# Two of eight u units moved behind the keys, a longer warm-up, the last slabs in halves

## The chip, the cores and the metric

The kernel runs on the 8 cores of one Trainium2 chip. Every core works on its own part of the tokens and the cores exchange nothing. The time is that of the slowest core, in microseconds (us) measured on the device. Cores 0 to 3 are one die, cores 4 to 7 the other.

## The reference, cut to what matters

One trunk layer is computed for a prompt of 512 positions and for eight sequences that decode one position each against 4096 cached positions. All numbers are fp32.

```python
z = rmsnorm(h, g_mix) @ w_in                       # 2048 x 5120
z_q, z_k, z_v, z_u, z_g = split(z)                 # five parts, 8 column blocks of 128 each
lam = exp(sum(lam_q1*lam_k1)) - exp(sum(lam_q2*lam_k2)) + lam_init
o   = rmsnorm(softmax(s1) v - lam*softmax(s2) v)   # differential attention, 8 heads, distance bias
u   = gelu(z_u); gv = rmsnorm(gelu(z_g), g_v)
sg  = u * (tril(W_s) @ gv + b)                     # per group, in chunks of 128 positions
h   = h + concat(o, sg) @ w_out
h   = h + square(relu(rmsnorm(h) @ w_up)) @ w_down
h   = h + (p @ W_p) * sigmoid(rmsnorm(h) @ W_g)
y   = rmsnorm(h, g_final)
```

## The kernel before

Each core owns 64 prompt positions and one decoding sequence (65 tokens). It projects q, u, k, v and v_g for what it needs, scores its decoding query against 32 gathered pages of cached keys (the page table says which), weighs 32 pages of cached values, and takes its 65 tokens through the wide matrices (w_out, w_up, w_down, w_ple_gate).

**Slabs.** All weights come as slabs of 1 MB (128 partitions x 2048 fp32), issued one by one by SyncE (SP) in the order in which TensorE (PE) uses them: 8 for q, 8 for u, 8 for k, 8 for v_g (called GV), 4 of x for the sums, 8 for v, and 160 of the wide matrices. Four slots hold the first 28: `weight_slot` 0, 1, 2 and `weight_slot_mix`. SP issues a slab when its slot's last holder has been used up. Two more slots, `weight_slot_keys` and `weight_slot_sums`, lie where the split inputs of the keys lie, and are free when all keys are done; the slots for the first wide slabs lie where the pages are and are free when the last value pages have been weighed. Four loads of the remaining tokens, `x_rest` (770 KB each), go between the slabs: behind slabs 4, 7, 10 and 13.

**The order on PE.** 14 warming matmuls (L925) while the first loads are under way; 8 units of q and 8 of u (L811, 16 matmuls of 129 columns each, one slab each); the sums of squares of the remaining tokens (L847, L948); the keys of 8 heads (L829), each 96 matmuls in three fp32r products over a split slab and split inputs, followed from the second head on by the scores of the head before (L858) and from the third on by the turning of the weights of the head two before (L866), which needs `mix_w` of VectorE (DVE, L1636); 8 units of GV, in whose first steps scores, weights and the softmax maximum of the pages (L797, from `mx_part`, L1668) stand; 16 sums over the keys (L887) with one pair of value pages each (L908); 8 units of v; then the wide pieces (L1096), two to a slab.

**What feeds it.** A key slab or a wide slab is used in two pieces. ScalarE (ACT) makes the high part of a piece (L1177, L1330) and DVE the low part (L1580, L1846). `x_rest` is squared by ACT (L1163), summed by GpSimd (POOL, L743, L756), scaled by DVE (L1518), and split by ACT (L1167) and DVE (L1491). POOL fetches the pages by indirect DMA (L722) once the sums of squares and the last u unit but one are done. DVE scores a page in two instructions (L1655, L1657); for every second page from the fourth on POOL does the first of the two (L734). `PAGES_IN_HEAD` says how many pages DVE scores in each head of keys. DVE also takes q and u out of PSUM (L1510, L1514), the keys (L1610, L1611) and GV (L1728).

The order on every engine is the order in which the code is written. Engines wait for each other through counting semaphores.

Of the kernel before, what the change touches and what calls it, by code (L numbers as in the profile page):

```python
# [27 lines left out]
P = 128  # L28
# [4 lines left out]
G = 8  # L33
# [7 lines left out]
TC = TO + OWN  # L41
# [27 lines left out]
K0 = U0 + G  # L69
GV0 = K0 + H  # L70
# [18 lines left out]
SLOTS_OF_UNITS = [0, 1, 2, SLOT_MIX] * 7  # L89
SLOTS_OF_UNITS += [SLOT_KEYS, SLOT_SUMS, 0, 1, 2] * 3 + [SLOT_KEYS]  # L90
# [89 lines left out]
E_K = E_U + G  # L180
E_GV = E_K + H
# [8 lines left out]
REST_BEHIND = (4, 7, 10, 13)  # L190

WARM = 14


def last_group(slab):

    if slab < X0:
        return slab
    if slab < V0:
        return E_X + SLAB_K * (slab - X0) + SLAB_K - 1  # L200
    return E_V + slab - V0

# [72 lines left out]
PAGES_IN_HEAD = (2, 4, 4, 4, 4, 4, 4, 6)  # L275
# [9 lines left out]
def banks_of(group):  # L285
    if E_K <= group < E_GV:
        return (0, 1) if (group - E_K) % 2 == 0 else (2, 3)
    return (group % ACC_BANKS,)

# [33 lines left out]
def build_layer(nc, t_in, t_out):  # L323
    with ExitStack() as ctx:
# [163 lines left out]
        slab_in = [sem(f"slab_in{s}") for s in range(SLOTS)]  # L488
        group_done = sem("group_done")
# [59 lines left out]
        def slab_source(s):  # L549
# [3 lines left out]
            if s < K0:  # L553
                return t_in["w_in"][3 * H + s - U0]
            if s < GV0:
                return t_in["w_in"][H + s - K0]
# [40 lines left out]
        def _(sp):  # L597
            def slab(s):
# [4 lines left out]
                elif K0 <= held < GV0:  # L603
# [8 lines left out]
                elif slot_of(s) in (SLOT_KEYS, SLOT_SUMS):  # L612

                    sp.wait_ge(group_done, E_GV)
# [14 lines left out]
                sp.dma_start(slot[slot_of(s)][:, :], slab_source(s)).then_inc(slab_in[slot_of(s)], 16)  # L629
# [153 lines left out]
        def _(pe):  # L783
# [155 lines left out]
            for g in range(G):  # L939
# [4 lines left out]
            pe.wait_ge(rest_summed, 1)  # L944
            pe.wait_ge(ss_root, 1)
            sum_squares(ps_s, TC, T)
            for c in range(SEQ // P):
                ins = pe.matmul(ps_s[:, KEY_SUMS + c:KEY_SUMS + c + 1], sumsq[:, 1 + c * P:1 + (c + 1) * P],  # L948
                                ones[:, 0:1], start=True, stop=True)
            ins.then_inc(ss_done, 1)  # L950
# [7 lines left out]
            for g in range(G):  # L958
                unit(GV0 + g, E_GV + g, chunk_cols, TC)
                if g == 0:  # L960
                    scores(H - 1)
                if g == 1:
                    turn_weights(H - 2)
                if g == 3:
                    turn_weights(H - 1)
                if g == 1:
                    turn_max()
                if g == 2:
# [1126 lines left out]
```

## Time and profile before

| | |
|---|---|
| time, median of 3 (lowest to highest) | 812.94 us (811.48 to 814.27) |
| the profiled execution | 812.64 us |
| its span, slowest core (core 6) | 810.8 us |
| spans of the eight cores | 802.8 to 810.8 us |
| busy share PE / DVE / ACT / POOL | 96% / 73% / 54% / 19% |
| moved by DMA | 256.89 MB, 317 GB/s on average |

The span goes from a core's first to its last instruction. Busy time of PE is modelled and counts matmuls that follow each other without a gap, so 96% says that PE hardly stood still, not that it was at its peak.

### The profile page before, as it was taken

The page shows a single profiled execution, that of the slowest core. Times are in us where ns is not written, and L with a number is a line of the kernel's source. Part 1 is how long each engine was busy: PE and PEld are TensorE (multiplying, and loading weights), DVE is VectorE, ACT ScalarE, POOL GpSimd, SP SyncE. Part 2 cuts the span into 40 slices and gives each one's busy share as a digit, 9 for nine tenths or more (in the row PEclk, how much of TensorE's full clock was granted, in tenths as well). Part 3 has the DMA queues.
Part 4 walks back from the last instruction along what each step waited for, and adds up shares of the span by engine and source line. Part 5 has one row for each costly group of instructions (what it writes and reads, how often), then busy time and mean ns, then how long its engine had stood idle before and what let it go on. Part 6 is the DMA issues. An engine that isn't in the chain of part 4 may idle for free.

```text
span 810.8 us, 10910 instructions; the slowest of 8 cores (802.8 to 810.8 us)
## 1 busy us (share of the span) xinstructions
PE 776.5 (96%) x4343; PEld 537.7 (66%) x4343; DVE 589.1 (73%) x682; ACT 436.8 (54%) x532; POOL 154.9 (19%) x127
## 2 busy tenths in 40 slices
PE   7999999999999999999999899999999999999995
PEld 7999989999856697565555445555545555554553
DVE  3476689894433336999888678888778787777796
ACT  2434122202412123788887668876667676666775
POOL 2155567682155100000011010110000000000000
PEclk9999999999999999999999999999999999999998
DMA  8999987889999999999999999999999999999991
GB/s 271 332 319 340 304 261 236 265 254 321 338 327 311 299 322 323 332 342 344 342 330 340 343 341 346 328 345 337 348 337 341 338 339 344 341 339 330 343 332 48
DMA packets 41020, 256.89 MB, mean 317 GB/s; under 512 B 4947, under 2 KB 5075, under 8 KB 14536
## 3 DMA queue, kind: packets, MB, share of 16 engines
q1 hardware_dynamic: 31274, 221.81, 81.2%
q0 software_dynamic: 9472, 33.99, 13.4%
q8 instruction: 34, 0.56, 0.3%
q10 hardware_dynamic: 224, 0.40, 0.2%
q14 instruction: 16, 0.13, 0.1%
HBM read 255.11 MB, written 1.07 MB: 316 GB/s over the span
## 4 chain that ended last, share of the span: by engine, by line
PE 47%; DMA 30%; DVE 7%; ACT 3%; issue 2%; POOL 1%; DVEq 0%; ACTq 0%; POOLq 0%
PE acc L1096 22%; DMA weight_slot<-wide 20%; DMA weight_slot_sums<-wide 9%; PE acc L811 7%; PE acc L829 7%; PE acc L887 6%; DVE w_lo L1846 3%; PE ps_on L908 2%; ACT w_hi L1330 2%; DVE w_lo_more L1846 1%; PE ps_t L866 1%; DMA page<-cache_k,rows 1%; DVE s_raw L1657 1%; PE ps_s L858 1%; POOL page L734 1%
## 5 line engine op out<-in xcount | busy, mean ns | idle before, releaser
L1846 DVE TENSOR_TENSOR w_lo<-weight_slot,w_hi 128x1024 fp32r<-128x1024 f32 x95 | 114.0, 1221 | 30.1 <-ACT w_hi L1330 29.3
L1330 ACT ACTIVATE w_hi<-weight_slot 128x1024 fp32r<-128x1024 f32 x95 | 98.9, 1057 | 51.6 <-DMA weight_slot<-wide 36.9
L1096 PE MATMUL acc<-w_hi,in_hi 128*65 128x512 f32 x288 | 114.9, 399 | 6.4 <-DVE w_lo L1846 5.3
L1096 PE MATMUL acc<-w_hi,in_lo 128*65 128x512 f32 x288 | 114.1, 396 | 0.0
L1096 PE MATMUL acc<-w_lo,in_hi 128*65 128x512 f32 x288 | 113.7, 395 | 0.0
L1096 PE MATMUL acc<-w_hi,hid_hi 128*65 128x512 f32 x192 | 78.6, 409 | 8.1 <-DVE w_lo L1846 7.6
L1096 PE MATMUL acc<-w_hi,hid_lo 128*65 128x512 f32 x192 | 75.6, 394 | 0.0
L1096 PE MATMUL acc<-w_lo,hid_hi 128*65 128x512 f32 x192 | 75.6, 394 | 0.0
L778 POOL TENSOR_TENSOR relu_sq<-relu 65x512 f32<-65x512 f32 x16 | 20.0, 1249 | 270.8 <-ACT relu L1424 270.8
L811 PE MATMUL acc<-x_chunk,weight_slot 128*128 128x129 f32 x544 | 64.1, 278 | 5.4 <-DMA weight_slot<-w_in 5.4
L811 PEld LDWEIGHTS acc<-x_chunk,weight_slot 128*128 128x128 f32 x544 | 63.0, 194 | 6.7 <-DVE x_chunk L1497 4.1
L1096 PEld LDWEIGHTS acc<-w_hi,in_hi 128*65 128x65 f32 x288 | 39.4, 137 | 37.0 <-DVE w_lo L1846 9.0
L1846 DVE TENSOR_TENSOR w_lo<-weight_slot_pages,w_hi 128x1024 fp32r<-128x1024 f32 x47 | 56.4, 1221 | 8.1 <-ACT w_hi L1330 7.6
L1096 PEld LDWEIGHTS acc<-w_hi,in_lo 128*65 128x65 f32 x288 | 39.2, 136 | 27.6 <-issue 0.4
L1330 ACT ACTIVATE w_hi<-weight_slot_pages 128x1024 fp32r<-128x1024 f32 x47 | 48.8, 1055 | 15.8 <-DMA weight_slot_pages<-wide 12.0
L1096 PEld LDWEIGHTS acc<-w_lo,in_hi 128*65 128x65 f32 x288 | 39.3, 136 | 24.4 <-issue 0.6
L829 PE MATMUL acc<-x_hi,w_hi 128*128 128x258 f32 (+1 forms) x256 | 52.4, 286 | 0.0
L829 PE MATMUL acc<-x_lo,w_hi 128*128 128x258 f32 (+1 forms) x256 | 51.6, 283 | 0.0
L829 PE MATMUL acc<-x_hi,w_lo 128*128 128x258 f32 (+1 forms) x256 | 51.5, 282 | 0.0
L1096 PEld LDWEIGHTS acc<-w_hi,hid_hi 128*65 128x65 f32 x192 | 26.0, 135 | 38.1 <-DVE w_lo L1846 18.0
L1846 DVE TENSOR_TENSOR w_lo<-weight_slot_dead,w_hi 128x1024 fp32r<-128x1024 f32 x33 | 39.7, 1222 | 12.8 <-ACT w_hi L1330 12.3
L1330 ACT ACTIVATE w_hi<-weight_slot_dead 128x1024 fp32r<-128x1024 f32 x33 | 34.5, 1061 | 20.2 <-DMA weight_slot_dead<-wide 16.2
(306 smaller groups left out, 1579.0 us busy)
## 6 DMA issues: line engine op xcount, KB each, us to landing
weight_slot<-wide SPq DMA_DIRECT2D x63, 1024.0 KB, 17.7
weight_slot_pages<-wide SPq DMA_DIRECT2D x31, 1024.0 KB, 16.8
weight_slot<-w_in SPq DMA_DIRECT2D x28, 1024.0 KB, 10.5
weight_slot_dead<-wide SPq DMA_DIRECT2D x22, 1024.0 KB, 17.8
weight_slot_sums<-wide SPq DMA_DIRECT2D x21, 1024.0 KB
weight_slot_keys<-wide SPq DMA_DIRECT2D x21, 1024.0 KB
weight_slot_mix<-w_in SPq DMA_DIRECT2D x7, 1024.0 KB
x_rest<-x_rest SPq DMA_DIRECT2D x4, 770.0 KB, 12.2
```

Of the source, the lines that this page charges most:

```text
L734: pool.tensor_tensor(keys_in, keys_in, q_all[:, :], ALU.mult).then_inc(k_times_pool, 1)
L778: pool.tensor_tensor(relu_sq[:, j % 2, :], relu[:, j % 2, :], relu[:, j % 2, :], ALU.mult).then_inc(relu_squared, 1)
L811: ins = pe.matmul(acc[:, bank, 0:cols], w[:, k, :], moving(k), start=(k == 0), stop=(k == KT - 1))
L829: ins = pe.matmul(acc[:, bank, 0:b - a], w[:, m % W_RING, at], x[:, k, a:b], start=(k == 0 and w is w_hi and x is x_hi), stop=(k == KT - 1 ...
L858: pe.matmul(ps_s[:, :], qd[:, h, :], k_t[:, h % 2, 1:TK], start=True, stop=True).then_inc(s_done, 1)
L866: ins = pe.matmul(ps_t[:, c * P:(c + 1) * P], pr[:, h % 2, c * P:(c + 1) * P], mix_w[:, h % 2, :], start=True, stop=True)
L887: ins = pe.matmul(acc[:, bank, :], x[:, n % X_RING, c, at:at + P], w[:, c, :], start=(c == 0 and x is xk_hi and w is wt_hi), stop=(c == SE ...
L908: ins = pe.matmul(ps_n[TILE * j:TILE * (j + 1), :], probs[:, g:g + 2, :].rearrange("p g c -> p (g c)"), page_at(PAGE_V, page_j)[:, i * BAN ...
L1096: ins = pe.matmul(acc[0:TO, bank, :], x[:, t, :], w[:, k * BANK:(k + 1) * BANK], start=(m == FIRST_PIECE[e] and k == 0 and ins is None), s ...
L1330: act.activation(wide_hi(m), slot[slot_of(s)][:, at:at + PIECE], ACT.Copy).then_inc(whi_done, 1)
L1657: dve.tensor_reduce(s_raw[:, g, :], keys_in.rearrange("p (c d) -> p c d", d=HD), AX.X, ALU.add).then_inc(k_used, 1)
L1846: dve.tensor_tensor(wide_lo(m), slot[slot_of(s)][:, at:at + PIECE], wide_hi(m).bitcast(F32), ALU.subtract).then_inc(wlo_done, 1)
```

## The change

- Order: six u units (`U_FIRST`) stand ahead of the keys; the other two stand behind them, ahead of the GV units. Slabs, slots, PSUM banks and semaphore counts follow. The 10 units behind the keys are one loop (n = 0 to 9), and scores, weights and softmax steps hang on n as they hung on g.
- The sums of squares of the remaining tokens stand in the middle of the first head's keys instead of ahead of them.
- `x_rest` loads stand behind slabs 3, 6, 9 and 12.
- Warm-up: 38 matmuls instead of 14.
- Pages: 4 instead of 6 in the last head of keys; the last two pages are scored in step n = 0, ahead of the maximum.
- DVE and ACT orders around the start of the keys are rearranged; the second scaling of `x_rest` stands behind the last query.
- The last four wide slabs are loaded in two halves each, with a semaphore for the second half.
- The loads of `ws_t` and `b_row` are issued by ACT in GV step 5 instead of 3.

```diff
-K0 = U0 + G
-GV0 = K0 + H
+U_FIRST = 6
+K0 = U0 + U_FIRST
+U_REST0 = K0 + H
+GV0 = U_REST0 + G - U_FIRST
...
-SLOTS_OF_UNITS = [0, 1, 2, SLOT_MIX] * 7
-SLOTS_OF_UNITS += [SLOT_KEYS, SLOT_SUMS, 0, 1, 2] * 3 + [SLOT_KEYS]
+SLOTS_OF_UNITS = [0, 1, 2, SLOT_MIX] * 6 + [0, 1, SLOT_KEYS, SLOT_SUMS, 2, SLOT_MIX]
+SLOTS_OF_UNITS += [0, 1, SLOT_KEYS, SLOT_SUMS, 2] * 2 + [0, 1, SLOT_KEYS, SLOT_SUMS]
...
-REST_BEHIND = (4, 7, 10, 13)
-
-WARM = 14
+REST_BEHIND = (3, 6, 9, 12)
+
+WARM = 38
...
-PAGES_IN_HEAD = (2, 4, 4, 4, 4, 4, 4, 6)
+PAGES_IN_HEAD = (2, 4, 4, 4, 4, 4, 4, 4)
...
-                sp.dma_start(slot[slot_of(s)][:, :], slab_source(s)).then_inc(slab_in[slot_of(s)], 16)
+                if s < SLABS - HALVED:
+                    sp.dma_start(slot[slot_of(s)][:, :], slab_source(s)).then_inc(slab_in[slot_of(s)], 16)
+                else:
+
+                    sp.dma_start(slot[slot_of(s)][:, 0:PIECE], slab_source(s)[:, 0:PIECE]
+                                 ).then_inc(slab_in[slot_of(s)], 16)
+                    sp.dma_start(slot[slot_of(s)][:, PIECE:], slab_source(s)[:, PIECE:]
+                                 ).then_inc(second_in[s - SLABS + HALVED], 16)
...
+                    if h == 0 and k == HALF_K:
+                        sum_rest_squares()
...
-            for g in range(G):
+            for g in range(U_FIRST):
                 unit(U0 + g, E_U + g, chunk_cols, TC)
...
-            for g in range(G):
-                unit(GV0 + g, E_GV + g, chunk_cols, TC)
-                if g == 0:
+            for n in range(G - U_FIRST + G):
+                if n < G - U_FIRST:
+                    unit(U_REST0 + n, E_U_REST + n, chunk_cols, TC)
+                else:
+                    g = n - (G - U_FIRST)
+                    unit(GV0 + g, E_GV + g, chunk_cols, TC)
+                if n == 0:
                     scores(H - 1)
-                if g == 1:
+                if n == 1:
                     turn_weights(H - 2)
-                if g == 3:
+                    turn_max()
+                if n == 2:
+                    spread_max()
+                if n == 3:
                     turn_weights(H - 1)
...
             rest_squares(3)
+            split_key_hi(0)
             rest_hi(3)
-            split_key_hi(0)
             split_key_hi(1)
+            split_key_hi(2)
             act.wait_ge(ss_done, 2)
...
-                if g == 0:
+                if n == 0:
+                    bias_and_max(H - 1)
                     score_pages(NPG)
                     softmax_max()
```

On PE, around the start of the keys, a row is a unit of u (16 matmuls from one slab, the slot's name at its end), the sums of squares (`ps_s`), or single key matmuls. Before:

```order
L811 MATMUL acc<-x_chunk,weight_slot_49 128x129 x16
L811 MATMUL acc<-x_chunk,weight_slot_50 128x129 x16
L811 MATMUL acc<-x_chunk,weight_slot_51 128x129 x16
L811 MATMUL acc<-x_chunk,weight_slot_mix 128x129 x16
L847 MATMUL ps_s<-sumsq,ones 128x385
L948 MATMUL ps_s<-ones,sumsq 128x1 x4
L829 MATMUL acc<-x_hi,w_hi 128x258
```

And now, at the same place:

```order
L833 MATMUL acc<-x_chunk,weight_slot_49 128x129 x16
L833 MATMUL acc<-x_chunk,weight_slot_50 128x129 x16
L853 MATMUL acc<-x_hi,w_hi 128x258
L853 MATMUL acc<-x_hi,w_hi 128x256
L853 MATMUL acc<-x_lo,w_hi 128x258
```

The keys follow the sixth u unit at once; the sums of squares have moved behind 48 key matmuls of the first head (8 of its 16 steps).

On SP, from the second slab on. Slots 49, 50, 51 are `weight_slot` 0, 1, 2. Before:

```order
L629 DMA weight_slot_50<-w_in 128x2048
L629 DMA weight_slot_51<-w_in 128x2048
L629 DMA weight_slot_mix<-w_in 128x2048
L629 DMA weight_slot_49<-w_in 128x2048
L632 DMA x_rest<-x_rest 128x1540
L629 DMA weight_slot_50<-w_in 128x2048
```

Now:

```order
L645 DMA weight_slot_50<-w_in 128x2048
L645 DMA weight_slot_51<-w_in 128x2048
L645 DMA weight_slot_mix<-w_in 128x2048
L654 DMA x_rest<-x_rest 128x1540
L645 DMA weight_slot_49<-w_in 128x2048
L645 DMA weight_slot_50<-w_in 128x2048
```

Each `x_rest` load has moved ahead of one slab; the same holds at the other three.

On DVE, in the first step behind the keys, from the taking out of the unit's result to the maximum over the pages. Before:

```order
L1728 TENSOR_TENSOR g_act<-acc,rstd 128x129
L1621 ISA sc,row_m<-ps_s,dist 128x512
L1621 ISA row_m 128x1
L1624 TENSOR_SCALAR row_n<-row_m 128x1
L1662 SCALAR_TENSOR_TENSOR probs<-s_raw,key_bias 128x512
L1668 TENSOR_REDUCE mx_part<-probs 128x16
```

Now:

```order
L1545 TENSOR_TENSOR u_act<-acc,rstd 128x65
L1650 ISA sc,row_m<-ps_s,dist 128x512
L1650 ISA row_m 128x1
L1653 TENSOR_SCALAR row_n<-row_m 128x1
L1684 TENSOR_TENSOR page<-page,ps_on 128x1024
L1686 TENSOR_REDUCE s_raw<-page 128x16 x2
L1691 SCALAR_TENSOR_TENSOR probs<-s_raw,key_bias 128x512
L1697 TENSOR_REDUCE mx_part<-probs 128x16
```

Three instructions, the scoring of the last two pages, have come between the last head's bias and the maximum.

## Rows read from the trace of the kernel before

**Rows 1.** Span and granted clock of the slowest core

```profile
core 6: 810.8 us, clock 0.993
```

**Rows 2.** Chain that ended last, core 6: start us, us, what

```profile
129.08 11.54 PE acc L829 x96
...
180.46 0.86 PE ps_s L858 x2
...
182.21 3.58 PE acc L811 x32
...
191.11 0.11 PE ps_on L797
```

**Rows 3.** The same chain in the wide stage

```profile
432.39 20.10 DMA weight_slot_sums<-wide
...
741.76 18.97 DMA weight_slot<-wide
...
773.98 28.00 PE acc L1096 x120
```

**Rows 4.** Windows: length, PE, PEld, DVE, ACT, POOL busy, clock, DMA share, GB/s

```profile
96.00:184.00 88.00, 86.25 (x687) 82.53 (x686) 78.39 (x105) 16.07 (x28) 65.12 (x45) 1.00 0.82 257
184.00:268.00 84.00, 84.00 (x541) 61.67 (x540) 35.22 (x62) 24.10 (x42) 32.14 (x28) 1.00 0.99 320
268.00:316.00 48.00, 47.55 (x372) 41.30 (x365) 17.03 (x60) 9.09 (x18) 0.00 (x0) 1.00 0.98 323
316.00:788.00 472.00, 455.23 (x1976) 257.20 (x1975) 391.00 (x368) 342.73 (x382) 19.99 (x16) 1.00 1.00 339
```

**Rows 5.** Timeline of PE before the keys: start, us, instructions, idle before

```profile
67.64 3.81 PE L811 MATMUL acc<-x_chunk,weight_slot 128*128 128x129 f32 x32 [1.49 <-DMA weight_slot<-w_in]
...
74.86 0.81 PE L847 MATMUL ps_s<-sumsq,ones 128*128 128x385 f32 x2
...
76.32 0.49 PE L829 MATMUL acc<-x_hi,w_hi 128*128 128x258 f32 x2
```

**Rows 6.** Timeline of ACT and POOL before the keys

```profile
65.07 1.49 ACT L1163 ACTIVATE x_sq<-x_rest 128x1540 f32<-128x1540 f32 x1 [7.49 <-DMA x_rest<-x_rest]
...
73.81 2.00 ACT L1177 ACTIVATE w_hi<-weight_slot 128x1024 fp32r<-128x1024 f32 x2 [3.93 <-DMA weight_slot<-w_in]
...
75.44 1.58 POOL L722 DMA_INDIRECT page<-cache_k,rows  x1 [0.84 <-issue]
```

**Rows 7.** Timeline of DVE, first heads of keys, and the wait of PE for it

```profile
77.31 2.55 DVE L1587 RECIPROCAL rstd<-rstd 128x385 f32<-128x385 f32 x1
...
81.67 0.36 DVE L1599 TENSOR_SCALAR lam_sel<-ident,lam 64x64 f32<-64x64 f32 x1
86.94 1.22 DVE L1655 TENSOR_TENSOR page<-page,ps_on 128x1024 f32<-128x1024 f32 x1 [4.92 <-issue]
...
114.64 1.16 PE L866 MATMUL ps_t<-mix_w,pr 128*128 128x128 f32 x8 [1.75 <-DVE mix_w L1636]
```

**Rows 8.** Timeline of DVE in the last head and behind the keys

```profile
170.84 1.21 DVE L1655 TENSOR_TENSOR page<-page,ps_on 128x1024 f32<-128x1024 f32 x1
...
174.34 1.21 DVE L1655 TENSOR_TENSOR page<-page,ps_on 128x1024 f32<-128x1024 f32 x1
...
187.96 0.68 DVE L1662 SCALAR_TENSOR_TENSOR probs<-s_raw,key_bias 128x512 f32<-128x512 f32 x1
188.67 1.03 DVE L1668 TENSOR_REDUCE mx_part<-probs 128x16 f32<-128x512 f32 x1
```

**Rows 9.** Timeline of SP: first wide slabs, in the pages' place

```profile
268.61 4.31 SPq L629 DMA_DIRECT2D weight_slot_pages<-wide  x2
```

**Rows 10.** Start of PE, timeline, and a window (columns as in rows 4)

```profile
1.01 6.33 PE L925 MATMUL ps_on<-ones 128*128 128x128 f32 x28 [1.01 <-POOL ones L690]
11.21 8.74 PE L811 MATMUL acc<-x_chunk,weight_slot 128*128 128x129 f32 x64 [3.86 <-DMA weight_slot<-w_in]
...
13.00:14.00 1.00, 1.00 (x7) 1.00 (x6) 1.00 (x1) 0.00 (x0) 0.00 (x0) 0.50 1.34 320
```

More of the change, by code:

```diff
@@ L179 @@
 E_Q, E_U = 0, H
-E_K = E_U + G
-E_GV = E_K + H
+E_K = E_U + U_FIRST
+E_U_REST = E_K + H
+E_GV = E_U_REST + G - U_FIRST
 E_X = E_GV + G
@@ L201, in last_group @@
     return E_V + slab - V0
+HALVED = 4
 OUT, UP, DOWN, GATE = "out", "up", "down", "gate"
@@ L285, in banks_of, with up_group @@
 def banks_of(group):
-    if E_K <= group < E_GV:
+    if E_K <= group < E_U_REST:
         return (0, 1) if (group - E_K) % 2 == 0 else (2, 3)
+    if group >= E_U_REST:
+        return ((group - E_U_REST) % ACC_BANKS,)
     return (group % ACC_BANKS,)
+def up_group(g):
+    return E_U + g if g < U_FIRST else E_U_REST + g - U_FIRST
 def previous_user(group):
@@ L488, in build_layer @@
         slab_in = [sem(f"slab_in{s}") for s in range(SLOTS)]
+        second_in = [sem(f"second_in{i}") for i in range(HALVED)]
         group_done = sem("group_done")
@@ L554, in slab_source @@
                 return t_in["w_in"][3 * H + s - U0]
+            if s < U_REST0:
+                return t_in["w_in"][H + s - K0]
             if s < GV0:
-                return t_in["w_in"][H + s - K0]
+                return t_in["w_in"][3 * H + U_FIRST + s - U_REST0]
             if s < X0:
@@ L942, in _, with sum_rest_squares @@
                     spread_query()
[L944 to L950, printed above, removed]
+            def sum_rest_squares():
+                pe.wait_ge(rest_summed, 1)
+                pe.wait_ge(ss_root, 1)
+                sum_squares(ps_s, TC, T)
+                for c in range(SEQ // P):
+                    ins = pe.matmul(ps_s[:, KEY_SUMS + c:KEY_SUMS + c + 1], sumsq[:, 1 + c * P:1 + (c + 1) * P],
+                                    ones[:, 0:1], start=True, stop=True)
+                ins.then_inc(ss_done, 1)
             for h in range(H):
@@ L1316, in split_hi @@
                 s = OUT0 + m // PIECES_PER_SLAB
-                act.wait_ge(slab_in[slot_of(s)], landed(s))
+                if s >= SLABS - HALVED and m % PIECES_PER_SLAB:
+                    act.wait_ge(second_in[s - SLABS + HALVED], 16)
+                else:
+                    act.wait_ge(slab_in[slot_of(s)], landed(s))
                 if m < W_PLACES:
@@ L1581, in split_key_lo @@
                                   w_hi[:, m % W_RING, :].bitcast(F32), ALU.subtract).then_inc(wlo_done, 1)
+            scale_rest(3)
+            up_gates(4)
             split_key_lo(0)
+            up_gates(5)
+            rest_lo(3)
             split_key_lo(1)
-            up_gates(7)
+            chunk_lo(3)
+            split_key_lo(2)
             dve.wait_ge(ss_root, 3)
@@ L1732, in _ @@
             join(H - 2)
-            for g in range(G):
-                gate_inputs(g)
-                if g == 0:
-                    bias_and_max(H - 1)
-                if g == 1:
-                    weights_out(H - 2)
-                if g == 2:
-                    join(H - 1)
-                if g == 3:
-                    weights_out(H - 1)
-                if g < 0:
-                    score_pages(2)
-                if g == 0:
+            for n in range(G - U_FIRST + G):
+                g = n - (G - U_FIRST)
+                if g < 0:
+                    up_gates(U_FIRST + n)
+                else:
+                    gate_inputs(g)
+                if n == 0:
+                    bias_and_max(H - 1)
                     score_pages(NPG)
                     softmax_max()
-                if g == 1:
+                if n == 1:
+                    weights_out(H - 2)
                     softmax_max_all()
-                if g == 2:
+                if n == 2:
+                    join(H - 1)
                     softmax_shift()
+                if n == 3:
+                    weights_out(H - 1)
                 if g == 5:
```

31 lines of the change are left out of this document (9 added, 22 removed).

## The prediction, made before the changed kernel ran

> **What bounds the kernel now.** I read the views in this order: the cores, the chain that ended last, windows of the stages, then the timelines of each engine around the places that the change touches.
>
> Core 6 is the slowest, at nearly full clock [rows 1]; the profiled run took 812.64 us, 1.84 more than its span, and lies 0.30 below the median of 812.94. I work on core 6 and add the difference found to 812.94.
>
> The chain has two parts. From the fourth head of keys on it lies on PE almost without a break: a head starts at 129.08, the last head ends at 180.46, the units behind follow at 182.21 [rows 2], and the windows show PE busy 84.00 of 84.00 us from 184 to 268 [rows 4]. From 432 on the chain steps again and again onto a DMA that brings a wide slab, and it ends with 28.00 us of matmuls without a wait [rows 3]. In the long wide window DMA is busy all the time at 339 GB/s [rows 4]: a slab of 1.049 MB takes 3.09 us there. So the end is set by when the last wide slabs come, and they come one after another with no gap from the time that the first may be issued. The first wide slabs go where the pages lie; SP issues them at 268.61 [rows 9], when PE has weighed those pages for the last time (L908). That is the hinge: until then the end hangs on PE's place in its own order, behind it on a stream of fixed length. DMA also looks full from 184 to 268 (0.99), but there it moves what PE's pace lets go (value pages as PE frees them), and it was no more than 0.82 busy from 96 to 184 [rows 4]: with the total of bytes fixed, the time is that total plus DMA's gaps.
>
> Thus I ask of each edit: how much earlier or later does PE weigh the last pages?
>
> **Start of the keys.** Slabs come in fixed order. `x_rest` 3 landed at 65.07, the slab of the seventh u unit let PE go at 67.64 after a wait of 1.49, the first key slab let ACT go at 73.81 [rows 5, 6]: two slabs in 6.17 us, 3.09 each. With two u slabs gone from ahead of it, the first key slab takes the seventh u slab's place: 67.6 instead of 73.8. `x_rest` 3 changes places with the slab ahead of it: 65.07 - 3.09 = 62.0, and that slab, of the sixth u unit, comes at 65.1; PE runs it until 68.7 (3.6 us a unit, the chain's 3.58 [rows 2]). Behind the landing a high half takes half of 2.00 us on ACT [rows 6] and a low half about 1.2 on DVE, then one small taking out of PSUM: keys start at 67.6 + 1.05 + 1.2 + 0.3 = 70.2. Before it was 76.32 [rows 5]: 6.1 earlier. The `x_rest` work between (square 1.49, scaling, high, low) started 3 us earlier and is asked for only at steps 8 and 12 of the first head, 6 and 10 us after its start; it is hidden.
>
> **What that leaves at the end of the keys.** The first heads are not paced by PE but by DVE. It starts to score at 86.94, when page 0 is there, and 27.7 us later PE waits 1.75 us for `mix_w` [rows 7]. When does this chain start now? POOL fetches page 0 at 75.44, once `x_rest` 3 is summed [rows 6]; now 3.1 earlier, 72.3. It landed 11.5 later, behind three key slabs and beside a fourth; now one slab less lies ahead: about 81. But DVE must also have finished its preparations (reciprocals to `lam_sel`): these took from 77.31 to 82.03, with one split of 1.2 inside that now stands ahead [rows 7]: 3.5 us. They wait for the sums of squares, which were done at 76.3 and now come at step 8: 70.2 + 5.8 + 1.45 = 77.4 (the 1.45 from 74.86 to 76.32 [rows 5]). ACT's root and the pass to DVE took 1.0: start 78.4, end 81.9. So DVE's chain starts at 82.0 instead of 86.9, 4.9 earlier, and `mix_w` with it. PE comes to that wait at 6.1 - 1.45 = 4.7 earlier, so the stall stays near 1.75 and everything to the end of the keys lies 4.8 us earlier. Bounds: 3.1 (only as early as the fetch) and 6.4 (6.1 - 1.45 + all of 1.75: no stall left).
>
> **Behind the keys.** Two units more stand there: 2 x 3.58 = 7.16 us of PE [rows 2], on a PE that had no wait there [rows 4]. DVE has 4 instead of 6 pages in the last head; it took 3.50 us for two pages (170.84 to 174.34 [rows 8]), and its lateness there falls on no wait of PE either before or after. But the two pages now stand ahead of the maximum, in step 0. `mx_part` ended at 189.70 [rows 8] and PE turned it at 191.11 [rows 2], its first chance at about 190.95; with 3.50 us more it ends at 193.20, and PE, in order, stands 193.3 - 191.0 = 2.3 us. Queued behind it is the next unit and with it all of PE's order; the value pages for the two places are late by some us too, but the first pair is weighed 25 us later. Bounds: 0 if DVE finds the pages' time in the unit ahead, 3.5.
>
> Where GV slabs come from: four slabs are ahead when the keys end, before (GV 0 to 3) and now (the two u, GV 0 and 1), and two slots open with the last key in both. A unit of 3.6 us frees a slot for a slab of 3.1 us, so PE keeps being served; I cost this at nothing, at most 1 us if pages and slabs meet. `ws_t` and `b_row`, issued later, have over 15 us until PE asks for them.
>
> **The rest.** Warm-up: the 14 matmuls took 6.33 us; the first two units then took 8.74 us, partly at a granted clock of 0.50, that is 1.2 of 2.4 GHz, to which it fell while PE stood still from 7.3 to 11.2 [rows 10]. The third and later ones take 3.6 each, so 8.74 - 7.2 = 1.5 us are lost. 24 more matmuls cost at the first 14's rate 24 x 0.45 = 10.8 us, at the rate of a unit's (0.225) 5.4: PE is free for the first unit at 12.7 (or at worst 18), not 11.2, and saves the 1.5 behind it. Either way the next slabs and `x_rest` in the stream decide: PE waits for the seventh u unit's slab today [rows 5], and the first key slab's landing does not hang on it. I take 0; bounds -0.5 (nothing is ahead of the slabs for long) and +3 (18 us, not all made up). The Trainium skill, "TensorE: Matmul & The Clock Gate", section on HAM oscillation, says that a PE left idle falls back to the halved clock and should be kept busy. By that rule the sum would be 1.5 lower. The trace agrees on the fall (0.50), and I count it only as a rival below.
>
> Halves: the last four slabs' first pieces can be split up to 1.5 us sooner. PE had no wait in the last 28.00 us [rows 3], so there is nothing to win on this core; bounds 0 and -1.2.
>
> **Sum** to the weighing of the last pages, so to the end: -4.8 (keys) + 7.2 (two units) + 2.3 (maximum) + 0 + 0 = +4.7 us. That is 817.6. Cross-check by bytes: DMA's gap during the keys grows, since two slabs (6.2 us) and two value pages (3.1) leave a stretch that ends only 4.8 sooner: +4.5.
>
> **Rivals.**
> - A, the sum above: 817.6; its own range, by its bounds, 815.4 to 820.
> - B, half is given back: between 268 and 316 DMA moves 323 GB/s and behind it 339 [rows 4]; if that stretch has room, 48 x (1 - 323/339) = 2.3 us of the delay are made up: 815.3. For it: 0.98 busy. Against: the slots there are freed by the same PE.
> - C, faster: the end is set by the stalls, not by PE's sum of work. If DVE's chain and PE meet without a wait (keys 6.4 earlier), the maximum is hidden (0), the halves take 1.2 off the end, and above all the two units fall into time in which PE would otherwise have stood behind the keys waiting for slabs or ACT. It decides from 4.7 us of such standing on; with all 7.2 hidden the time is 812.9 - 4.8 + 2.3 = 810.4. Against: no idle time of PE from 184 to 268 [rows 4].
> - D, slower still: the first unit waits for the warm-up at the slow rate (+3) or the first page is late (keys only 3.1 earlier, +1.7): 820 to 822.
> - E, the warm start reaches the end: 817.6 - 1.5 = 816.1. It needs PE, not the slabs, to pace the q and u units.
> - That the change does nothing: the order is fixed by code, so it does what it says.
>
> **How the numbers follow.** A 0.55, B 0.13, C 0.15, D 0.08, E 0.09. A measurement of this kernel can tell about 0.3%, 2.4 us: below 810.5 or above 815.4. Slower takes A nearly whole (0.52), D, and 0.07 of E and B together: 0.67. Same gets most of B, the low ends of A and E and the upper part of C: 0.20. Faster is the rest of C and mishaps of my account: 0.13. Likeliest 817.6; eight in ten: 811.5 to 820.5, since C reaches below and D above.
>
> **What would show it.** Right: first key matmul near 70.2; page scoring from 82; PE's wait for `mix_w` still 1 to 2.5 us near 109; last key near 175.6; a new wait of about 2.3 us before the turning of the maximum; first wide slab into the pages' place at 273.3; DMA share during the keys lower than 0.82; no wait of PE in the last 28 us. Wrong: a first wide slab at or before 268.6 (then PE had room that I don't see), or one at 273 with an end that is not later, which would mean that the stream behind the hinge has slack. Most of the risk lies in the first page's landing and in that slack.

## The result, and the profile after

| | before | after |
|---|---|---|
| time, median | 811.70 us (10 runs) | 819.85 us (9 runs) |
| after / before | | 1.0090, 95% interval 1.0075 to 1.0105 |
| the profiled execution | 812.64 us | 820.61 us |
| spans of the eight cores | 802.8 to 810.8, mean 807.5 | 811.9 to 818.8, mean 815.2 |

The changed kernel is slower by 7.3 us (6.1 to 8.5). The prediction had 817.6 us and +4.7. Where the cores of a die showed a lower granted clock than the others, I leave those cores out here and below ("undisturbed" are the cores that stay), and where this left too few whole executions for a ratio, I compare means of the spans over the undisturbed cores of all executions: 806.95 us before and 814.38 after.

Spans and clocks of the cores after. Core 4 is now the slowest; I go on with core 6, whose rows of before are shown, and give means over the cores where they matter.

```profile
core 4: 818.8 us, clock 0.992
core 5: 817.5 us, clock 0.991
core 6: 814.0 us, clock 0.990
core 7: 814.2 us, clock 0.990
```

The hinge first, that is the time at which SyncE may issue the first wide slab. SyncE's timeline, core 6: this slab goes into the pages' place at 273.89, where [rows 9] had 268.61.

```profile
273.89 4.32 SPq L645 DMA_DIRECT2D weight_slot_pages<-wide  x2
```

It is 5.28 us later; over the eight cores the mean goes from 268.73 to 274.02, 5.29 later. So the place is as forecast and the size near it (4.7), and the other 2 us lie behind it. Now the steps that lead to it, core 6.

TensorE's timeline, from the start to the first key matmul (beside [rows 5, 10]), at the middle of the first head, at the turning of the first weights (beside [rows 7]) and behind the keys:

```profile
1.02 11.22 PE L949 MATMUL ps_on<-ones 128*128 128x128 f32 x76 [1.02 <-POOL ones L712]
12.08 7.31 PE L833 MATMUL acc<-x_chunk,weight_slot 128*128 128x129 f32 x64
...
51.68 3.81 PE L833 MATMUL acc<-x_chunk,weight_slot 128*128 128x129 f32 x32 [1.82 <-DMA weight_slot<-w_in]
...
60.62 7.44 PE L833 MATMUL acc<-x_chunk,weight_slot 128*128 128x129 f32 x64
69.86 0.51 PE L853 MATMUL acc<-x_hi,w_hi 128*128 128x258 f32 x2 [1.80 <-DVE u_act L1545]
...
77.23 0.81 PE L871 MATMUL ps_s<-sumsq,ones 128*128 128x385 f32 x2
77.88 0.95 PE L973 MATMUL ps_s<-ones,sumsq 128*128 128x1 f32 x8
...
110.74 1.16 PE L890 MATMUL ps_t<-mix_w,pr 128*128 128x128 f32 x8 [1.25 <-DVE mix_w L1665]
...
189.02 0.28 PE L819 MATMUL ps_on<-ident,mx_part 128*16 128x128 f32 x1 [1.79 <-DVE mx_part L1697]
```

The warm-up ends at 12.2 and the first two units take 7.31 us, not 8.74: at full clock. PE then stands for a slab at 51.68 and for VectorE at 69.86. The sums are at 77.23, the wait for `mix_w` is 1.25 us (1.75 was forecast; 1.25 to 1.28 on all eight cores), and ahead of the maximum's turning stands the forecast new wait, 1.79 us.

VectorE's timeline, at the start of page scoring (beside [rows 7]) and behind the keys (beside [rows 8]):

```profile
68.03 1.64 DVE L1605 TENSOR_TENSOR w_lo<-weight_slot,w_hi 128x1024 fp32r<-128x1024 f32 x1 [3.41 <-ACT w_hi L1204]
69.59 0.21 DVE L1545 TENSOR_TENSOR u_act<-acc,rstd 128x65 f32<-128x65 f32 x1
...
79.63 2.56 DVE L1617 RECIPROCAL rstd<-rstd 128x385 f32<-128x385 f32 x1 [5.28 <-ACT rstd_key L1176]
...
82.78 0.26 DVE L1628 TENSOR_SCALAR lam_sel<-ident,lam 64x64 f32<-64x64 f32 x1
83.07 1.22 DVE L1684 TENSOR_TENSOR page<-page,ps_on 128x1024 f32<-128x1024 f32 x1
84.33 1.22 DVE L1686 TENSOR_REDUCE s_raw<-page 128x16 f32<-128x1024 f32 x1
...
183.60 1.21 DVE L1684 TENSOR_TENSOR page<-page,ps_on 128x1024 f32<-128x1024 f32 x1
184.85 2.35 DVE L1686 TENSOR_REDUCE s_raw<-page 128x16 f32<-128x1024 f32 x2
187.23 0.69 DVE L1691 SCALAR_TENSOR_TENSOR probs<-s_raw,key_bias 128x512 f32<-128x512 f32 x1
187.96 1.01 DVE L1697 TENSOR_REDUCE mx_part<-probs 128x16 f32<-128x512 f32 x1
```

Scoring starts without an idle gap behind `lam_sel`, on all eight cores: the page was there, the preparations were last. Before, VectorE stood idle 1.55 to 5.84 us between `lam_sel` and the page. The preparations follow the reciprocals, which waited 5.28 us for ScalarE's roots and so for PE's sums.

Where each milestone lies in the two profiles, worked out from the timelines of all eight cores (means, us):

| | before | after | forecast move | move |
|---|---|---|---|---|
| first key matmul | 76.89 | 71.08 | -6.1 | -5.8 |
| start of the first page's reduction (L1657, L1686) | 87.91 | 84.42 | -4.9 | -3.5 |
| last key matmul ends | 180.53 | 176.67 | -4.8 | -3.9 |
| first wide slab into the pages' place | 268.73 | 274.02 | +4.7 | +5.3 |
| end of span | 807.50 | 815.19 | +4.7 | +7.7 |

One regularity in these timelines carries the explanation. From the start of the first page's reduction (called "the first page" from here on) to the end of the last head there are 92.25 us on every core after, within 0.02, and 92.21 to 92.27 on six cores before; the other two of before, 4 and 5, have 94.2 and 93.3 and only 102.5 and 103.1 from the first key matmul to the end. So at full clock either VectorE's scoring sets the pace in the heads (92.25 from the first page) or PE does (about 102.6 from the first key matmul, 102.1 to 103.4 on single cores), whichever is later. From the last key matmul to the first wide slab PE does work of a nearly fixed length: 88.15 us on seven cores before (88.63 on the eighth), 97.31 to 97.39 on all eight after.

Windows of core 6 (columns as in [rows 4]). The first line is the kernel before from 76 to 96, the others are the changed kernel, from 96 on in the stretches of [rows 4]:

```profile
76.00:96.00 20.00, 20.00 (x169) 20.00 (x169) 13.59 (x20) 6.39 (x9) 9.68 (x11) 1.00 1.00 321
...
76.00:96.00 20.00, 20.00 (x166) 19.73 (x165) 14.58 (x20) 5.33 (x8) 8.84 (x9) 1.00 0.87 271
96.00:184.00 88.00, 86.75 (x687) 82.55 (x687) 74.61 (x111) 17.42 (x32) 61.63 (x42) 1.00 0.83 252
184.00:268.00 84.00, 82.21 (x542) 62.30 (x541) 33.31 (x52) 20.38 (x35) 29.52 (x26) 1.00 0.97 314
268.00:316.00 48.00, 48.00 (x366) 40.43 (x366) 17.19 (x49) 10.03 (x19) 2.86 (x2) 1.00 0.97 318
```

From 96 to 184 DMA was 0.82 busy and is 0.83: its share did not fall there, against what I had written. It fell from 76 to 96, from 1.00 to 0.87, and DMA moves less data from 96 on, 252 instead of 257 GB/s, and at 184 to 268 and 268 to 316 too (314 for 320, 318 for 323). By those rates 88 x 5 + 84 x 6 + 48 x 5 = 1184 KB less come between 96 and 316 than before, 3.5 us at 339 GB/s; the rest of the delay is from ahead of 96, where the mean from the start is 307 GB/s for 315, 96 x 8 = 768 KB or 2.3 us.

The chain of waits at the end, core 4: DMA of wide slabs, then 28.00 us of matmuls without a wait, as [rows 3].

```profile
745.44 18.86 DMA weight_slot<-wide
...
782.13 28.00 PE acc L1123 x120
```

### The profile page after: what moved, and what is told of

The parts are those of the page before. It is cut to its first block, busy times and chain, and to the rows that moved or that the text cites. A ratio compares the mean times of both kernels' runs of the same rounds, so it can differ in the third digit from the quotient of the medians.

```text
span 818.8 us, 11010 instructions; the slowest of 8 cores (811.9 to 818.8 us)
## 1 busy us (share of the span) xinstructions
PE 784.5 (96%) x4391; PEld 543.0 (66%) x4391; DVE 587.4 (72%) x682; ACT 437.4 (53%) x532; POOL 150.8 (18%) x127
## 4 chain that ended last, share of the span: by engine, by line
PE 53%; DMA 31%; DVE 8%; ACT 3%; issue 2%; POOL 1%; SPq 0%; DVEq 0%; ACTq 0%; POOLq 0%
DMA weight_slot<-wide 24%; PE acc L1123 24%; PE acc L833 11%; PE acc L853 7%; PE acc L911 6%; DMA weight_slot<-w_in 5%; DVE w_lo L1874 3%; DMA weight_slot_pages<-wide 3%; PE ps_on L932 2%; ACT w_hi L1361 2%; DVE w_lo_more L1874 2%; DVE s_raw L1686 1%; PE ps_t L890 1%; DVE w_lo L1605 1%; PE ps_s L882 1%
## 5 line engine op out<-in xcount | busy, mean ns | idle before, releaser
L800 POOL TENSOR_TENSOR relu_sq<-relu 65x512 f32<-65x512 f32 x16 | 20.2, 1265 | 271.4 <-ACT relu L1455 271.4
L1361 ACT ACTIVATE w_hi<-weight_slot_pages 128x1024 fp32r<-128x1024 f32 x47 | 48.9, 1055 | 17.0 <-DMA weight_slot_pages<-wide 12.6
L1874 DVE TENSOR_TENSOR w_lo<-weight_slot_keys,w_hi 128x1024 fp32r<-128x1024 f32 x32 | 38.6, 1222 | 13.2 <-ACT w_hi L1361 12.8
```

The source lines that it names most:

```text
L800: pool.tensor_tensor(relu_sq[:, j % 2, :], relu[:, j % 2, :], relu[:, j % 2, :], ALU.mult).then_inc(relu_squared, 1)
L1361: act.activation(wide_hi(m), slot[slot_of(s)][:, at:at + PIECE], ACT.Copy).then_inc(whi_done, 1)
L1874: dve.tensor_tensor(wide_lo(m), slot[slot_of(s)][:, at:at + PIECE], wide_hi(m).bitcast(F32), ALU.subtract).then_inc(wlo_done, 1)
```

## The experiments

Each kernel was timed beside the kernel before, in three groups, each on another chip. Three dots in a code cut stand for lines left out.

### First group: parts taken out of the changed kernel

```diff
-U_FIRST = 6
+U_FIRST = 8
...
```

All eight u units stand ahead of the keys again; slots and VectorE's order follow. The rest of the change stays.

> The changed kernel with all eight u units ahead of the keys; the rest of the change stays. Theory (the sum of PE's in-order work up to the hinge): keys start near 75 instead of 69.9, the last head ends near 180.2, the maximum's stall of about 1.8 us stays, the first wide slab goes into the pages' place near 270.2 on core 6 (268.6 before, 273.9 after), and the time is 1.5 us above the kernel before, so some 5.5 us below the changed kernel: ratio to before 1.001 to 1.003. Rival (the two units cost nothing, the extra 7 us come from the other parts): ratio stays at 1.007 to 1.010.

Mean span 812.72, 5.8 above before (1.5 was expected) and 1.7 below the changed kernel. In the profile the time from the last key matmul to the first wide slab is 90.16 to 90.25 us on all six undisturbed cores, where the changed kernel has 97.31 to 97.39: the two units cost 7.15, exactly their work. The first key matmul comes on average 5.9 later than in the changed kernel (77.02, one core at 81.6 in it; 75 was expected), no earlier than before. PE still waits 1.79 us before it turns the maximum, so that wait is not of the moved units. The hinge is at 272.4 (271.5 without the late core), 2.8 to 3.7 above before: the sum for PE's order was right in kind, and the parts other than the two units cost more than the 1.5 expected. With as many units ahead as before and keys that start at the same time, this profile also shows where: the first page comes 12.92 to 12.96 us behind the first key matmul, before 8.4 to 12.6, so it comes 2.1 later (89.96 for 87.91) and the last key matmul 1.7 later (182.19); the wait for the maximum adds 2.0. This kernel's hinge alone does not make 5.8.

```diff
-HALVED = 4
+HALVED = 0
```


> The changed kernel with the last four slabs whole. Theory (halves cost and give nothing): hinge near 273.9, ratio to before 1.0075 to 1.0105 as with the change, within 0.5 us. Rival (halves slow the last slabs, which would be part of the 2 us that the measured time has beyond the sum of 4.7): ratio 1.006 to 1.007. Second rival (the halves hid something at the end): up to 1.2 us more, ratio 1.0105.

Mean span 814.85, 0.5 above the changed kernel, and the hinge at 274.3: no effect of the halves that these spans could tell.

```diff
-WARM = 38
+WARM = 14
```


> The changed kernel with 14 warm-up matmuls instead of 38. Theory (slabs pace PE up to the keys): PE starts its first unit at 11.2 instead of 12.1 and takes 1.5 us more for the first two, but the keys still start at 69.9 within 0.3 us and the ratio to before is the changed kernel's 1.009 within 0.0007. Rival (the warm start reaches the end): 1.5 us slower, ratio 1.011. Second rival (the later start of PE costs): 0.9 us faster, 1.008.

The first key matmul comes at 70.99 (71.08 after), the last ends at 176.38 (176.67), the hinge is at 273.74 (274.02). Up to the hinge the theory holds. The mean span, 812.62, is 1.8 us below the changed kernel's, from six executions; the profile shows no cause of it ahead of the hinge, and behind the hinge 538.7 us for 541.2. I tried the reverse on the kernel before in the second group.

```diff
-PAGES_IN_HEAD = (2, 4, 4, 4, 4, 4, 4, 4)
+PAGES_IN_HEAD = (2, 4, 4, 4, 4, 4, 4, 6)
```


> The changed kernel with six pages scored in the last head again, none ahead of the maximum. Theory: the wait of PE of 1.79 us before it turns the maximum is gone, the hinge comes 1.8 us earlier (272.1 on core 6), and the ratio to before falls by 0.0022 to about 1.007. Rival: DVE is late in the last head instead (it had 4.4 us of idle time from 174 to 182 and two pages take 3.5 to 4.9), PE waits elsewhere, for k_t, weights or the maximum, and the hinge stays within 0.5 us of 273.9.

From the last key matmul to the hinge 95.30 us on all four undisturbed cores instead of 97.3, hinge 272.0 instead of 274.0, mean span 812.95, 1.4 less. (The ratio over four whole executions is 1.0202, 1.0165 to 1.0240, but in three of them two or four cores had a granted clock of 0.96; the fourth took 823.47.) TensorE's timeline of core 2 has no wait at the maximum any more:

```profile
184.70 1.05 PE L890 MATMUL ps_t<-mix_w,pr 128*128 128x128 f32 x8
185.59 0.27 PE L819 MATMUL ps_on<-ident,mx_part 128*16 128x128 f32 x1
```

On those four cores the end of the last head stays 92.25 behind the first page: two more pages in the last head cost nothing. So 2.0 us of the 5.3 are the two pages ahead of the maximum, and they bought nothing.

### Second group: parts put into the kernel before

On this chip the mean granted clock was 0.93 to 0.97 on all cores in every profile, and the median of before was 832.9; ratios are less sharp, and there is no profile of before at this clock.

```diff
-PAGES_IN_HEAD = (2, 4, 4, 4, 4, 4, 4, 6)
+PAGES_IN_HEAD = (2, 4, 4, 4, 4, 4, 4, 4)
```


> The kernel before with four pages instead of six in the last head, so that the last two stand ahead of the maximum; nothing else. Theory: DVE ends the maximum's part 3.1 to 3.6 us later, PE stands 2.0 us ahead of its turning, and from the end of the last head to the first wide slab in the pages' place there are 90.15 us instead of 88.15; the time is 2.0 us longer, ratio 1.0025. Rival: the two pages were late in the last head too and nothing changes: 88.15, ratio 1.000.

Ratio 1.0032 (0.9979 to 1.0084), which takes in theory and rival. From the last key matmul to the turning of the maximum 12.44 us on all cores, where the other kernels on this chip had 10.5 on 19 of 24 cores and at most 11.2: 1.95 us, the theory's wait. The absolute times expected, 88.15 and 90.15, were for full clock and are not met here.

```diff
-WARM = 14
+WARM = 38
```


> The kernel before with 38 warm-up matmuls instead of 14; nothing else. Theory (slabs pace PE up to the keys): no change at the keys' start (75.2 to 78.3 over the cores) nor at the end: ratio 1.000 within 0.0007. Rival: the changed kernel's mean span over undisturbed cores fell by 1.8 us with 14 warm-up matmuls (814.4 to 812.6) although the first wide slab came at the same time; if that is real and not scatter, this kernel is 1.8 us slower than before, ratio 1.002.

Ratio 1.0014 (0.9983 to 1.0045). In the mean of its 12 executions it took 831.4 us, before 832.5 (29 executions, without six of 852 us and more), at a mean granted clock of 0.951 against 0.946. The rival's 1.8 us more are not seen, but its ratio of 1.002 lies inside the interval: this run does not decide.

```diff
-                sp.dma_start(slot[slot_of(s)][:, :], slab_source(s)).then_inc(slab_in[slot_of(s)], 16)
+                if s < SLABS - HALVED:
...
+                    sp.dma_start(slot[slot_of(s)][:, PIECE:], slab_source(s)[:, PIECE:]
...
```


> The kernel before with the last four slabs in two transfers each; nothing else. Theory: from the issue of the last slab to the end 30.6 us as before, ratio 1.000 within 0.0007. Rival (halves shorten the end): 1.2 us less, 0.9985. Second rival (eight transfers of half a row are slower): 0.5 to 1 us more, 1.001.

Ratio 1.0001 (0.9941 to 1.0062). No effect seen, but the interval is wider than what either rival stands for (1.2 us less, 0.5 to 1 more); the expected 30.6 us behind the last slab are not comparable at this clock.

```diff
-REST_BEHIND = (4, 7, 10, 13)
+REST_BEHIND = (3, 6, 9, 12)
...
+                    if h == 0 and k == HALF_K:
+                        sum_rest_squares()
...
```


> The kernel before with only the preparation of the keys as in the changed kernel: x_rest one slab earlier, the sums of squares at step 8 of the first head, the splits ordered as there; eight units ahead, six pages in the last head, 14 warm-up matmuls, whole slabs. Theory (DVE's scoring paces the heads, it starts 12.97 us behind the first key matmul, and the last head ends 92.25 us behind the first scored page, both as in every profile of the changed kernel): keys start 1.45 us earlier than before, scoring at 88.3 to 90 instead of 86.4 to 90.0, last head ends 0 to 0.8 later than before, hinge 268.7 to 269.5 as the mean over the cores (268.7 before), ratio 1.000 to 1.001. Rival (PE's order paces the heads): all is 1.45 us earlier, hinge mean 267.3, ratio 0.998.

Ratio 1.0009 (0.9963 to 1.0054): not told apart by time. By the profile the first key matmul comes at 80.5, 0.8 to 1.9 earlier than in the three others on this chip, the first page at 94.1, 5 to 6 later, and the last head ends at 188.1, as in theirs (187.1 to 188.1). The gain at the start is gone by the end of the heads. Neither theory nor rival is met in its numbers: the last head ends 93.2 to 95.5 us behind the first page here, not 92.25. In the three other kernels the first page comes only 6.8 us behind the first key matmul, and PE sets the pace with 103.8 to 109.1 us, so that a later first page had room.

### Third group: the explanation used

The runs above say what to undo: the sums at step 8 hold VectorE's scoring, and the two pages hold the maximum.

The changed kernel once more, without an edit:

> The changed kernel once more, unchanged, on another chip. Its first measurement was 7.3 us (6.1 to 8.5) above before, while the first wide slab came only 5.3 us later as the mean over the cores. Theory 1 (the stretch from that slab to the end scatters by executions, 538.8 us before and 541.2 after in one profile each): last head to first wide slab 97.3 us again, and the ratio to before comes nearer to 1.0065. Theory 2 (something in the change makes that stretch 2 us longer): 97.3 as well, but ratio 1.009 again and 540.5 or more from the slab to the end.

Ratio 1.0046 (1.003 to 1.0062), less than the first 1.0090, and for a reason that neither theory had: on this chip the kernel before was slower, not the changed one faster (median of the undisturbed executions of before 816.6 us here, 811.7 on the first chip; changed 820.9 and 819.9). The hinge is at 274.67 and the stretch from it to the end takes 541.5 us, as the second theory had it, whose ratio of 1.009 did not come. At what clock before ran there is shown further below.

```diff
-PAGES_IN_HEAD = (2, 4, 4, 4, 4, 4, 4, 4)
+PAGES_IN_HEAD = (2, 4, 4, 4, 4, 4, 4, 6)
...
-                    if h == 0 and k == HALF_K:
-                        sum_rest_squares()
...
+            sum_rest_squares()
             for h in range(H):
                 keys(h)
```


> The changed kernel with the sums of squares ahead of the first head again, where PE stood 1.80 us for DVE, and six pages in the last head. Theory (DVE's scoring paces the heads; in the change it starts 12.97 us behind the first key matmul because the sums stand at step 8; the maximum's stall is from the two pages): scoring is first ended near 82.3 instead of 84.3, the last head ends 92.25 behind it at 174.5, from there to the first wide slab 95.3 instead of 97.3; hinge 270 as the mean over the cores on an undisturbed chip, ratio 1.0030 to 1.0050. Rival (page 0 is not there earlier than 84 or PE paces the heads): last head ends at 176 to 176.6, hinge 271.5 to 272, ratio 1.0065.

Ratio 0.9981 (0.9965 to 0.9997), 5.3 us below the changed kernel on the same chip (means 815.7 and 821.0). Core 6:

```profile
68.90 0.91 PE L869 MATMUL ps_s<-sumsq,ones 128*128 128x385 f32 x2
69.65 0.95 PE L971 MATMUL ps_s<-ones,sumsq 128*128 128x1 f32 x8
70.46 0.49 PE L851 MATMUL acc<-x_hi,w_hi 128*128 128x258 f32 x2
```

```profile
74.78 2.56 DVE L1616 RECIPROCAL rstd<-rstd 128x385 f32<-128x385 f32 x1
...
78.32 1.22 DVE L1683 TENSOR_TENSOR page<-page,ps_on 128x1024 f32<-128x1024 f32 x1
```

The sums fill most of the time in which PE stood for VectorE (as the mean the first key matmul comes at 72.82, 1.2 later than on this chip with the changed kernel), and the first page is scored from 78.32 on; in the changed kernel's first profile this core began at 83.07. As means over the cores against the same chip's changed kernel: first page 82.04 (84.89), last key matmul 175.46 (177.14), hinge 270.87 (274.67). The page now comes early enough for PE to be the pacer on seven of eight cores: 102.1 to 103.4 us from the first key matmul to the end, 102.6 as the mean, near what cores 4 and 5 had before. The first page came as the theory had it (82.3), the last head 1.0 later (174.5), since there the rival's pacer took over. It is the fastest time on this chip, but before was held back there; at the first chip's clock, before's hinge of 268.7 would still be 2.1 us earlier than this kernel's. So it mends the change and is not shown to beat the kernel before where the clock is full.

```diff
-U_FIRST = 6
+U_FIRST = 7
...
```

This stands on top of the last edit; slots and VectorE's order follow.

> The same as the last one but seven u units ahead of the keys and one behind. Theory: keys start 2.9 to 3.6 us later, PE now paces the heads (first key matmul to the end of the last head 102.6 us), the last head ends near 177.1, one unit of 3.58 us less stands behind it, hinge near 268.8 where before has 268.7: ratio 0.999 to 1.001. Rival (slabs pace the start): keys start 3 us later and all else is kept, hinge 269.3 to 270, ratio 1.002 to 1.003.

Ratio 1.0011 (0.9986 to 1.0035). Keys start at 76.80, 4.0 later than with six, not 2.9 to 3.6, PE paces the heads (102.60), and the hinge is at 271.4, not 268.8. The theory's pacer was right and its start of the keys was not: the sums no longer fall into a gap of PE's (75.19 on core 6, right behind the last unit). Seven is not better than six.

```diff
+                if i == X_PARTS - 1:
+                    pool.wait_ge(part_added, 2)
+                    width = 0
...
             scale_rest(3)
+            for step, width in enumerate((PART_K // 2, PART_K // 4)):
...
+                dve.tensor_tensor(x_sq[:, a:a + width, :], x_sq[:, a:a + width, :], x_sq[:, a + width:a + 2 * width, :],
...
```


> The kernel before with two of the last additions of squares of x_rest moved from GpSimd to VectorE, so that GpSimd can fetch page 0 about 2 us earlier. Theory (on most cores of the kernel before the last head ends 92.25 us behind the first scored page, which waits for page 0, and PE alone would need 102.6 us from the first key matmul, which is 1.1 us less than it takes as the mean): first scored page 1.5 to 2 us earlier, last head ends 1.1 us earlier as the mean over the cores, hinge 267.6, ratio 0.9985. Rival (page 0 lands when the slabs ahead of it have, whenever it is asked for): no change, 1.000.

Ratio 0.9998 (0.9979 to 1.0017). The first page follows the first key matmul by 6.8 to 7.9 us (8.4 to 12.6 before, on the first chip), and PE paces the heads (102.1 to 102.9). That looks as expected, but it is not shown to be the edit's: the three kernels of the second group that keep the sums ahead of the keys had 6.8 us without it, at a reduced clock, and this one ran at 0.976 to 0.985 with keys that started at 80.1 (76.9 before, on the first chip). The hinge came at 271.9, not 267.6. The 1.1 us are inside the interval's reach and not shown.

## Why the prediction was right, and why its sum was too small

The time lies inside the range of 811.5 to 820.5, near its upper end: of the 7.3 us about 2 come from a stretch for which the sum had no term. Up to the hinge the mechanism held, term by term as follows. (One slip of the sums: rival D's late first page gives 817.6 + 1.7 = 819.3, not 820. It bears on nothing.)

**Where the end hangs.** Right. The hinge moved by 5.3 against 4.7, and behind it the stream of wide slabs has no room to give back: rival B (half given back between 268 and 316) fell. From the issue of the first wide slab to that of the 41st there are 137.7 to 137.8 us on all cores in both kernels.

**Start of the keys.** -5.8 for -6.1: right, and on core 6 by the path foretold: ScalarE got the slab at 66.94 (67.6), VectorE made the low half from 68.03 to 69.67 and took the sixth u unit out behind it, and the keys started at 69.86 (70.2). The prediction's own times leave PE standing there from 68.7 to 70.2, and it stood 1.80 on this core (0.94 to 2.04 on five cores, 0.32 on three). It did not ask what could fill this wait: the sums, 1.45 us of PE, stood ahead of the keys before and were moved away from just this place.

**Start of the scoring.** The order of events was right (sums at step 8, root, reciprocals, page already there). The page's fetch started at 69.43 on core 6, not at 72.3, which changed nothing, as the preparations were last. On six cores the first page comes 12.95 to 12.98 us behind the first key matmul; forecast were 82.0 - 70.2 = 11.8 and 1.25 for the first of the two instructions, 13.05. On cores 0 and 6 it is 14.5, where the clock fell (below). The move of the mean is only -3.5: the first page stands 13.3 us behind the first key matmul as the mean now, 11.0 before, so 2.3 of the 5.8 us are lost, and the prediction had 1.2, sized on core 6, where it was 11.9 before. As the heads follow at 92.25 (92.6 before as the mean, as PE set the pace on two cores), the last key matmul came 3.9 earlier, not 4.8. This is the term ahead of the hinge that was mis-sized, by 0.9.

**Two units behind the keys.** +7.16 forecast, +7.15 measured by the experiment that puts them back. **The pages ahead of the maximum.** +2.3 forecast, +2.0 by the difference of 97.3 and 95.3; the wait of PE in the rows is 1.79. The pages put the end of `mx_part` 12.4 us behind the last key matmul on core 6, where it was 9.2: 3.2, not 3.5. Sum of the three: -3.9 + 7.2 + 2.0 = +5.3, the hinge.

**Warm-up.** 0 up to the hinge: right on the first chip (first key matmul at 70.99 with 14 and 71.08 with 38 matmuls). PE was free for the first unit at 12.08, where I had 12.7. Rival E is not the answer on the first chip; on the third it may be, below.

**Halves.** 0: nothing against it, as far as the runs can tell (814.85 against 814.38, and 1.0001 with 0.6% to either side).

**Behind the hinge.** Forecast 0, measured +2.4 (538.8 to 541.2 us from the first wide slab to the end, one profile each), and by the mean spans +2.1. This is the larger part of what the sum lacks. In the seven other profiles of the changed kernel and its variants (groups one and three, in their order, undisturbed cores) the stretch takes 539.8, 539.8, 538.7, 539.7, 541.5, 540.1 and 541.4; before has one such profile, 538.8, and its variant on the third chip 539.8. The halves don't make it (539.8 without them), and with eight units ahead it is 1.0 longer than before as well. Within one execution it differs between pairs of neighbouring cores by more than that. Mean span less hinge tells the same: 2.1 more than before in the changed kernel, and 2.1, 2.3, 0.7 and 2.7 in its four variants of the first group. The least is again the one with 14 warming matmuls, and by profiles the three kernels with 14 have 538.7, 538.8 and 539.8, the seven with 38 have 539.7 to 541.5. That the longer warm-up costs something behind the hinge is thus an open rival; its reverse on the kernel before has an interval that takes in both answers. What the 2 us are is not settled: this, scatter of single executions in the stretch that DMA bounds, or a cause that these runs don't isolate.

## What the runs showed of the hardware that was not expected

**The clock falls behind a short stand in mid-run, on some cores.** Windows of core 6 after, around the first keys (columns as in [rows 4]):

```profile
60.00:70.00 10.00, 8.20 (x72) 7.95 (x72) 4.18 (x6) 4.54 (x4) 6.57 (x5) 1.00 0.97 332
71.20:74.40 3.20, 3.20 (x17) 3.20 (x16) 3.15 (x4) 0.07 (x1) 2.59 (x3) 0.50 1.01 370
74.40:80.00 5.60, 5.60 (x46) 5.33 (x45) 0.37 (x1) 1.12 (x3) 4.99 (x7) 0.99 1.00 320
```

PE had stood 1.80 us for VectorE until 69.86, and from 71.2 to 74.4 it was granted 0.50, that is 1.2 of 2.4 GHz: the key matmuls there take 0.63 us a pair instead of 0.40, and core 6 loses 1.5 us up to the first page (14.5 for 13.0). Core 0 stood 2.04 us and had the same fall (0.57 from 72 to 76); cores 1, 2 and 7 stood 0.94, 1.02 and 1.34 at that place and had none. Four more cores had such a fall earlier, behind a stand for a slab: cores 3, 4 and 5 behind 2.02, 2.23 and 1.86 us at 53 to 54 (core 3 was granted 0.50 from 53.7 to 57), core 7 behind 1.76 us at 29.6 (0.50 from 30.8 to 34.1). But stands of 1.94, 1.91 and 1.82 us for a slab, at 52 to 54 on cores 1, 2 and 6, were not followed by one (1.00 from 50 to 60). The Trainium skill, "TensorE: Matmul & The Clock Gate", in its section on HAM oscillation, says that a PE which waits too long falls back to the halved clock; six cores show the fall, and stands of nearly the same length on three others show that the length of one stand does not decide it here. So a short wait of PE can cost nearly its own length once more.

**The warm-up and the clock of a restrained chip.** Windows from 20 us on, core 0, on the third chip: first the kernel before with the additions moved (14 warming matmuls), then the changed kernel (38).

```profile
20.00:40.00 20.00, 20.00 (x157) 19.81 (x157) 7.92 (x14) 7.57 (x16) 3.98 (x2) 0.86 1.00 320
40.00:80.00 40.00, 40.00 (x315) 38.78 (x315) 23.26 (x35) 13.02 (x14) 16.30 (x10) 0.89 0.97 309
```

```profile
20.00:40.00 20.00, 16.89 (x148) 16.64 (x148) 7.32 (x14) 8.13 (x17) 3.81 (x2) 1.00 1.00 336
40.00:80.00 40.00, 36.43 (x304) 34.69 (x302) 20.57 (x33) 13.32 (x15) 19.52 (x15) 1.00 0.99 330
```

At 0.86 and 0.89 PE has no gap left and paces the u units itself; at 1.00 it waits for slabs. The 0.86 is a mean: from 25.2 to 40 this core was granted 0.81. Over the undisturbed executions there, the two kernels with 14 warming matmuls had a mean clock of 0.981 and 0.980 (31 and 9), the three with 38 had 0.989 to 0.991 (8, 12 and 11). On the second chip the warm-up alone had 0.951 where the four kernels with 14 had 0.945 to 0.948. On the third, before was 4.9 us slower than on the first, and the changed kernel 1.0: this is how its ratio came to 1.0046 there. That it is the warm-up and not another part that the three share isn't isolated: the second chip points to it faintly, no run settles it.

**Pairs of cores share a pace in the wide stage.** From the first wide slab to the end cores 6 and 7 of the mended kernel took 535.4 and 535.6 us, the six others 538.6 to 543.4; with seven units ahead cores 4 and 5 took 536.9 and 536.8, the others 541.6 to 544.1. It is not so in every pair: cores 2 and 3 of the changed kernel took 542.9 and 539.4. A single core's span thus tells only differences of several us; the fixed lengths ahead of that stage gave 2.0 us for the maximum and 7.15 for the two units.

## What to carry to other kernels

Find the milestone from which the rest has a fixed length, and the two or three lengths that lead to it (here 102.6 us on one engine, 92.25 on another, and 88.15 behind both); each edit is then a question of which of them is last, and a profile gives such a length to a tenth of a microsecond where run times scatter by several. An earlier start is worth only what the later of the two pacers gives: keys that started 5.8 us earlier were paid with 7.2 us of units that nothing hid, and the last key matmul was only 3.9 earlier. A wait that an edit leaves on the busiest engine is a place for work: the sums fitted there. Size such a sum on the mean over the cores, not on the slowest one, and measure a change on more than one chip before a half per cent is believed.
